# State-space stage with four records loaded ahead and sliced transfers, and attention that streams the values and drops the turn of its output

## The chip, the cores and the metric

The kernel runs on one NeuronCore of one Trainium2 chip. The metric is the device time of one launch in microseconds (us), taken as the median of the runs. Before the change it is 3350.86 us (three runs, 3345.94 to 3356.57).

## What is computed

One decoder block on x (1 x 2048 x 1024, float32): a modulation vector from c, one input projection, two token mixers that run on its output, a merge with an output projection, and a mixture of 32 experts. The change touches the two mixers and the tables that one of them reads.

```python
# attention: 8 heads of 64, three patterns (window, dilation) = (128, 1), (512, 4), (2048, 16)
s = einsum('bnqrhd,bnkrhd->bnrhqk', qb, kc) * head_dim ** -0.5 + bias   # 128 queries x 256 keys
m = max(s); p = exp(s - m); l = sum(p)
o = einsum('bnrhqk,bnkrhd->bnqrhd', p, vc) / l      # the three patterns are merged later by m and l
# state-space layer: 32 groups of 16 channels, 64 complex states each
h[t] = a_bar * h[t-1] + b_bar @ u[t]                # scan over 2048 tokens
y = gelu(real(c_mat @ h) + d_skip * u)
```

## The kernel before

The program is a list of stages with a barrier of all engines between them: `stage_modulation`, `stage_projection`, `stage_ssm`, `stage_attention`, `stage_branches`, `stage_mix`, then routing, experts and output. Everything is float32. Each `Ctx` holds the buffers and semaphores of a stage; where it closes, all engines meet, the semaphores are cleared, and all meet again (`Ctx.__exit__`, L78). The order of the work within a stage is written out by hand, engine by engine, and every wait is a semaphore count. All loads of these stages are issued by SyncE (SP), in program order; the stores of attention are issued by GpSimd (POOL).

**Tables.** The modulation stage builds, for each of the 32 groups of the state-space layer, a record in DRAM (`s_rec`, 128 rows of REC = 1408 floats): two 192-column pieces that map the input to states, 2 x 256 columns that map states to outputs (columns 384 to 895), and 2 x 256 columns of the short convolution inside a chunk (columns 896 to 1407). `spread_tables` (L390) completes the records by DRAM-to-DRAM copies: two of 2 MB (L396) and sixteen of 512 KB in rows of 1 KB (L399). SP issues them in the projection stage, at tile 1, ahead of that tile's store (L758) and of the load of tile 3 (L543).

**Projection** (L686). 16 token tiles, twice: once for the q, k, v, u columns (stored to `s_qkvu`, 2048 floats a token) and once for the gates. TensorE makes three 128x512 products for every k and column block. The raw weights come through four buffers of 128 x 1024 floats (`w_raw`, L538).

**State-space stage** (L1199). The 2048 tokens are 128 chunks of 16. SP loads all of u (4 MB, rows of 2 KB, L1243), the two rotation tables (2 MB each, L1245), `rho`, and then a record per group into four buffers (L1252); record n waits until the outputs of group n - 4 are in PSUM. Before record 28 it issues the three bias tables of attention (1 MB each, rows of 1 KB, `load_bias`, L530). For each group GpSimd gathers 256 columns of u (`ug`, L1268), TensorE turns them (L1278), ScalarE copies them out (`uT`, L1323), TensorE makes the states' inputs (`psB`, L1289), VectorE rotates, scans and rotates back (L1350 to L1360, `rot_sb` and `rho_sb` in it), TensorE adds the outputs (`psY`, L1297 to L1302) and ScalarE applies gelu into `y_chunks` (L1327). TensorE runs turn(n+1), states(n), outputs(n-1). After the last record SP issues the first two q/k and v tiles of attention, waits for group 31, and stores all of y (4 MB, rows of 2 KB, L1258); the stage ends when that has landed. The middle 24 groups run in a hardware loop.

**Attention** (L963). 48 units: 16 of each pattern, 128 queries and 8 heads in each. A unit has a previous key block (`has_prev`) in pattern 0 except its first unit, in three of four units of pattern 1, and never in pattern 2. A step m is one pair of heads, so there are 192 steps, 108 of them with a previous block. In a step TensorE runs, in this order: the scores of step m+2 (L1078), in the first two steps of the units of pattern 0 the turn of the next unit's q or k (L1059), the turn of the probabilities of step m (L1088), the values of step m-1 (L1103), and in the last step of a unit the turn of the output of the unit before (`turn_o`, L1067). The values product holds v (128 x 64) as the loaded operand and streams the turned probabilities (128 columns), so its output comes out turned, head dimension on partitions, in `ps_o`; the two heads of a step go to partitions 0 to 63 and 64 to 127. A float32 product is two instructions in the trace, a turn is one. ScalarE copies `ps_o` to `oT` (L1174), TensorE turns it back through `ps_qk` (L1067), VectorE copies it to `osb` (`evac_o`, L1153), and GpSimd stores it (L1048). `ps_qk` is one bank that the turns of q, k and output share, in the order of the list `order` (L991 to L995). VectorE's other work in a step is bias and maximum (L1144), and the copies of turned q and k (`evac_qk`, L1130); ScalarE's is exp (L1183) and the copy of the turned probabilities (L1195).

## Time and profile before

| What | us |
|---|---|
| median of three runs | 3350.86 |
| lowest, highest | 3345.94, 3356.57 |
| the profiled execution, its own time | 3348.11 |
| its span in the trace | 3346.3 |
| TensorE busy / weight loads | 2852.3 / 2200.2 |
| VectorE / ScalarE / GpSimd busy | 1748.0 / 1233.2 / 355.5 |
| state-space stage, from its first load to attention's first instruction | 976.1 to 1111.3 |
| attention, to its last store | 1111.3 to 1547.1 |
| mean granted TensorE clock | 0.903 |

All times in the trace count from the start of the span. Matmuls are pipelined: the duration of a group of them is from the start of the first to the end of the last, and the distance between the starts of two groups is what the first one costs. The granted clock is a share of 2.4 GHz, and it has two levels, 1.0 and 0.5.

### The profile page before, as it was taken

The numbers are of one execution on the slowest core, as the hardware profiler recorded it, in microseconds if no ns is written. First come the engines' busy times: TensorE is split into PE (matmuls) and PEld (weight loads), VectorE is DVE, ScalarE is ACT, GpSimd is POOL, SyncE is SP. The second block draws the span as 40 slices with busy tenths as digits, with TensorE's granted clock in tenths as the row PEclk, the third lists the DMA queues.
The fourth block names the chain that finished last, engine by engine and source line by source line (L and its number), as shares of the span: only waits on it lengthen the run. The fifth ranks groups of instructions, "written<-read, shape, count | busy, mean of one in ns | idle before, by whom it ended". The sixth has DMA issues, their size and how long they took to land. (4 is left out here: it accounts for less than half of the span.)

```text
span 3346.3 us, 43979 instructions
## 1 busy us (share of the span) xinstructions
PE 2852.3 (85%) x13938; PEld 2200.2 (66%) x13939; DVE 1748.0 (52%) x3553; ACT 1233.2 (37%) x2158; POOL 355.5 (11%) x477
## 2 busy tenths in 40 slices
PE   5788999999969899996998999598999999988930
PEld 2267787787858565554787887476777777766720
DVE  6753633425105464443775544656655655566746
ACT  0221012111102576654221332246454555455623
POOL 5501110111101000000000000100000100000024
PEclk9889999999989899955999999699999999988965
DMA  7763423212148431124454432558663657569768
GB/s 231 262 220 107 151 75 120 99 58 91 66 165 279 156 108 59 59 65 155 147 187 157 160 140 107 195 201 301 225 240 136 231 191 261 195 252 337 264 223 285
DMA packets 239034, 582.27 MB, mean 174 GB/s; under 512 B 39299, under 2 KB 74131, under 8 KB 232252
## 3 DMA queue, kind: packets, MB, share of 16 engines
q1 hardware_dynamic: 207932, 482.71, 41.3%
q0 software_dynamic: 19168, 65.43, 5.5%
q10 hardware_dynamic: 11808, 32.51, 2.4%
q8 instruction: 71, 1.16, 0.1%
q14 instruction: 55, 0.45, 0.0%
HBM read 446.98 MB, written 150.90 MB: 179 GB/s over the span
## 5 line engine op out<-in xcount | busy, mean ns | idle before, releaser
L857 PE MATMUL pso<-w_in_hi,h_hi 128*128 128x512 f32 x1024 | 410.9, 401 | 25.3 <-issue 12.2
L857 PE MATMUL pso<-w_in_lo,h_hi 128*128 128x512 f32 x1024 | 405.2, 396 | 0.0
L857 PE MATMUL pso<-w_in_hi,h_lo 128*128 128x512 f32 x1024 | 402.8, 393 | 0.0
L1984 DVE TENSOR_TENSOR w_lo<-w_lo,w_hi (+1 forms) x132 | 293.2, 2282 | 0.0
L1978 ACT ACTIVATE w_hi<-w_lo (+1 forms) x132 | 241.3, 1902 | 86.7 <-DMA w_lo<-in_w_dram 86.5
L857 PEld LDWEIGHTS pso<-w_in_hi,h_hi 128*128 128x128 f32 x1024 | 195.4, 191 | 68.6 <-issue 21.2
L2445 DVE TENSOR_TENSOR w_lo<-w_raw,w_hi 128x2048 fp32r<-128x2048 f32 x100 | 224.3, 2284 | 24.7 <-ACT w_hi L2403 24.5
L2359 PE MATMUL ps_g<-w_hi,xgT_hi 128*128 x400 | 179.8, 449 | 61.8 <-DVE w_lo L1984 51.6
L857 PEld LDWEIGHTS pso<-w_in_lo,h_hi 128*128 128x128 f32 x1024 | 194.9, 190 | 44.9
L857 PEld LDWEIGHTS pso<-w_in_hi,h_lo 128*128 128x128 f32 x1024 | 195.3, 191 | 42.1
L1183 ACT ACTIVATE probs<-probs,negmax 128x256 f32<-128x256 f32 (+1 forms) x384 | 173.2, 454 | 116.0 <-DVE negmax L1147 115.8
L2403 ACT ACTIVATE w_hi<-w_raw 128x2048 fp32r<-128x2048 f32 x100 | 185.5, 1906 | 0.0
L2340 PE MATMUL ps_y<-w_hi,actT_hi 128*128 128x512 f32 x400 | 161.8, 405 | 13.7 <-DVE w_lo L2445 13.7
L2359 PE MATMUL ps_g<-w_hi,xgT_lo 128*128 x400 | 173.0, 433 | 0.0
L1078 PE MATMUL ps_s<-kT_all,qT_all 64*128 64x256 f32 (+1 forms) x768 | 171.4, 530 | 1.4 <-DVE kT_all L1130 1.0
L2359 PE MATMUL ps_g<-w_lo,xgT_hi 128*128 x400 | 171.2, 428 | 0.0
L906 DVE TENSOR_SCALAR h_exact<-pst,acol,bcol 128x128 f32<-128x128 f32 x256 | 84.4, 401 | 155.8 <-PE pst L850 151.9
L2359 PE MATMUL ps_u<-w_hi,xgT_lo 128*128 x400 | 158.6, 396 | 0.0
L2359 PE MATMUL ps_u<-w_hi,xgT_hi 128*128 x400 | 158.5, 396 | 0.0
L2359 PE MATMUL ps_u<-w_lo,xgT_hi 128*128 x400 | 158.5, 396 | 0.0
L2340 PE MATMUL ps_y<-w_lo,actT_hi 128*128 128x512 f32 x400 | 156.8, 392 | 0.0
L2340 PE MATMUL ps_y<-w_hi,actT_lo 128*128 128x512 f32 x400 | 156.4, 391 | 0.0
(390 smaller groups left out, 5450.0 us busy)
## 6 DMA issues: line engine op xcount, KB each, us to landing
w_lo<-in_w_dram SPq DMA_DIRECT2D x64, 2048.0 KB, 14.5
w_raw<-in_w_dram SPq DMA_DIRECT2D x32, 2048.0 KB, 9.0
s_yb<-yo ACTq DMA_DIRECT2D x50, 512.0 KB, 4.6
wmod<-in_w_mod_dram SPq DMA_DIRECT2D x48, 512.0 KB, 5.6
rec<-s_rec SPq DMA_DIRECT2D x32, 704.0 KB, 4.2
xt<-in_x_dram SPq DMA_DIRECT2D x32, 512.0 KB, 5.5
w_raw<-in_w_in_dram SPq DMA_DIRECT2D x32, 512.0 KB, 5.5
s_qkvu<-proj_st SPq DMA_DIRECT2D x16, 1024.0 KB, 4.7
```

Of the source, the lines that this page charges most:

```text
L857: mm = nc.tensor.matmul(pso[n][:, :], a[b][:, k, :], w[:, k, cols], start=k == 0 and m == 0, stop=k == KD - 1 and m == 2)
L906: v.tensor_scalar(h[:, k, :], pst[k // 4][:, k % 4, :], g["acol"][:, 0, k:k + 1], g["bcol"][:, 0, k:k + 1], ALU.mult, ALU.add).then_inc(ht, 1)
L1078: mm = nc.tensor.matmul(slot(m, h)[:, (0 if has_prev(u) else P):], queries(u, lo, hi, j), keys(u, lo, hi, j), start=True, stop=True)
L1183: e = nc.scalar.activation(pr[m % 4][:, h, k0:], pr[m % 4][:, h, k0:], ACT.Exp, bias=nm[m % 4][:, h:h + 1], accum_out=osb[u % 4][:, AW + N ...
L1978: nc.scalar.activation(w13_piece(E["hi13"], side, j), w13_piece(E["lo13"], side, j).bitcast(F32), ACT.Copy).then_inc(E["hi_d"], 1)
L1984: v.tensor_tensor(w13_piece(E["lo13"], side, j), w13_piece(E["lo13"], side, j).bitcast(F32), w13_piece(E["hi13"], side, j), ALU.subtract). ...
L2340: mm = nc.tensor.matmul(psY[:, h, :], a[:, k, :], w[:, k, 512 * h:512 * h + 512], start=k == 0 and q == 0, stop=k == KE - 1 and q == 2)
L2359: mm = nc.tensor.matmul(o[:, :], xp[:, k, :], wp[:, ds(side, 1), m, k, :].rearrange("p a n -> p (a n)"), start=k == 0 and q == 0, stop=k = ...
L2403: nc.scalar.activation(w2_piece(w2h, j), w2_piece(w2r, j), ACT.Copy).then_inc(w2h_d[j], 1)
L2445: v.tensor_tensor(w2_piece(w2l, j), w2_piece(w2r, j), w2_piece(w2h, j), ALU.subtract).then_inc(w2l_d[j], 1)
```

## The change

- REC falls to 1280: the second convolution piece keeps only the 128 columns that are read. Eight of the sixteen copies of L399 move rows of 512 B instead of 1 KB.
- The four record buffers live from the modulation stage to the end of attention, in a `Ctx` of their own; `w_raw` is a view of them. Records 0 to 3 are loaded in the projection stage, at tile 17 of 32.
- In the state-space stage u and the rotation tables are loaded in four slices of 128 columns (u: rows of 512 B) and eight groups: slices 0 and 1 at the start, slice 2 behind record 6, slice 3 behind record 14. y is stored in four slices (rows of 512 B), behind records 12, 20 and 28 and at the end. The bias, q/k and v loads of attention are issued behind record 31. The loop is unrolled.
- In attention the values product holds the turned probabilities (128 x 128) and streams v (64 columns). Its output is not turned: VectorE copies `ps_o` straight to `osb`. `turn_o`, `oT` and its copy on ScalarE are gone. `evac_o(u-1)` stands behind the bias of the second step of unit u, ahead of `evac_qk`; the values of the first step of unit u wait for it.

```diff
-REC = 2 * 192 + 4 * 256
+REC = 2 * 192 + 3 * 256 + 128
...
-        sp.dma_start(rec[:, CH_S * r:CH_S * r + CH_S, 896 + 256 * k:1152 + 256 * k],
-                     kp[:, :, 256 - CH_S * s:512 - CH_S * s]).then_inc(g["t_st"], 16)
+        sp.dma_start(rec[:, CH_S * r:CH_S * r + CH_S, 896 + 256 * k:1152 + 128 * k],
+                     kp[:, :, 256 + 128 * k - CH_S * s:512 - CH_S * s]).then_inc(g["t_st"], 16)
...
+def record_buffers(c):
+    return {"rec": [c.sb(f"rec{b}", [P, REC]) for b in range(4)], "rec_in": [c.sem(f"rec_in{b}") for b in range(4)]}
+def load_record(sp, S, R, n):
+    sp.dma_start(R["rec"][n % 4][:, :], S["rec"][n]).then_inc(R["rec_in"][n % 4], 16)
...
-        "wr": [c.sb(f"w_raw{b}", [P, W_CHUNK]) for b in range(N_RAW)], ...
+        "wr": [R["rec"][b][:, 0:W_CHUNK] for b in range(N_RAW)], ...
...
+                    if known(u) and u == NT + 1:
+                        sp.wait_ge(w_lo, 4 * KD)
+                        sp.wait_ge(g["t_st"], 16 * (LC + 2))
+                        for n in range(4):
+                            load_record(sp, S, R, n)
...
-                def turn_o(u):
-                    pe.wait_ge(ot_d, u + 1)
-                    pe.wait_ge(t_ev, turned(f"o{u}") - 1)
-                    for n in range(NP_):
-                        mm = nc.tensor.transpose(ps_t[:, n, :], oT[u % 2][:, n, :], g["ident"][:, :])
-                    mm.then_inc(t_ps, 1)
...
                         if u:
-                            pe.wait_ge(ot_d, u)
+                            pe.wait_ge(o_ev, u)
                     pe.wait_ge(p_sb, m + 1)
                     has = has_prev(u)
-                    for w in range(0 if has else 1, 2):
-                        for h in range(2):
-                            hh = head(j, h)
-                            mm = nc.tensor.matmul(ps_o[HD * h:HD * h + HD, j, :], vv[(u - 1 + w) % 4][:, hh * HD:(hh + 1) * HD],
-                                                  pT[m % 2][:, h, w, :], start=not (has and w), stop=w == 1)
+                    for h in range(2):
+                        hh = head(j, h)
+                        for w in range(0 if has else 1, 2):
+                            mm = nc.tensor.matmul(ps_o[:, hh, :], pT[m % 2][:, h, w, :], vv[(u - 1 + w) % 4][:, hh * HD:(hh + 1) * HD],
+                                                  start=not (has and w), stop=w == 1)
...
                 def evac_o(u):
-                    v.wait_ge(t_ps, turned(f"o{u}"))
+                    v.wait_ge(pv, NP_ * u + NP_)
                     v.wait_ge(ex, NP_ * u + NP_)
-                    v.tensor_copy(osb[u % 4][:, 0:AW], ps_t[:, :, :].rearrange("p h d -> p (h d)")).then_inc(t_ev, 1)
+                    v.tensor_copy(osb[u % 4][:, 0:AW], ps_o[:, :, :].rearrange("p h d -> p (h d)")).then_inc(o_ev, 1)
...
                     bias_max(m)
-                    if j == 0 and u > 1:
-                        evac_o(u - 2)
+                    if j == 1 and u:
+                        evac_o(u - 1)
                     if j in (1, 2) and u + 1 < NT:
                         evac_qk(u + 1, j - 1)
...
-                def evac_oT(u):
-                    act.wait_ge(pv, NP_ * u + NP_)
-                    if u > 1:
-                        act.wait_ge(t_ps, turned(f"o{u - 2}"))
-                    nc.scalar.activation(oT[u % 2][:, :, :], ps_o[:, :, :], ACT.Copy).then_inc(ot_d, 1)
...
+                def load_slice(k):
+                    cols, gs = slice(P * k, P * k + P), slice(8 * k, 8 * k + 8)
+                    sp.dma_start(u[:, :, cols], uv[:, :, 3 * AW + P * k:3 * AW + P * k + P]).then_inc(u_in[k], 16)
+                    for n in range(2):
+                        sp.dma_start(rot[n][:, gs, :], S["rot"][n][:, gs, :]).then_inc(rot_in[k], 16)
+                def store_slice(k):
+                    sp.wait_ge(y_done, 8 * k + 8)
+                    sp.dma_start(yv[:, :, P * k:P * k + P], y[:, :, P * k:P * k + P]).then_inc(y_st, 16)
+                sp.dma_start(rho[:, :], S["rho"]).then_inc(rho_in, 16)
+                for k in range(2):
+                    load_slice(k)
+                for n in range(4, NG_S):
+                    sp.wait_ge(y_ps, n - 3)
+                    load_record(sp, S, R, n)
+                    if n in (6, 14):
+                        load_slice(n // 8 + 2)
+                    if n in (12, 20, 28):
+                        store_slice((n - 12) // 8)
                 sp.wait_ge(g["copies_st"], 16)
...
+                load_bias(sp, g, S)
                 for n in range(2):
                     load_qk(sp, g, S, n)
                     load_v(sp, g, S, n)
-                sp.wait_ge(y_done, NG_S)
-                sp.dma_start(S["y"].rearrange("(j s) n -> j s n", s=LC), y[:, :, :]).then_inc(y_st, 16)
-                sp.wait_ge(y_st, 16)
+                store_slice(3)
+                sp.wait_ge(y_st, 64)
```

## Rows read from the trace of the kernel before

**Rows 1.** The page, part 2: granted clock in 40 slices of 83.7 us.

```profile
PEclk9889999999989899955999999699999999988965
```

**Rows 2.** Timeline of the state-space stage's start (start, duration, engine, line, names, count).

```profile
976.10 0.65 SPq L1243 DMA_DIRECT2D u_chunks<-s_qkvu  x1
...
989.69 0.74 POOL L1268 COPY ug<-u_chunks 128x256 f32<-128x256 f32 x2 [58.40 <-DMA u_chunks<-s_qkvu]
...
1001.38 2.05 PE L1289 MATMUL psB<-uT,rec 128*128 128x128 f32 x8 [10.13 <-DMA rec<-s_rec]
```

**Rows 3.** Timeline, TensorE, one group of the loop in that stage.

```profile
1065.32 0.38 PE L1278 MATMUL psU<-ident,ug 128*128 128x128 f32 x2
1065.54 1.06 PE L1289 MATMUL psB<-uT,rec 128*128 128x128 f32 x8
...
1067.95 0.38 PE L1278 MATMUL psU<-ident,ug 128*128 128x128 f32 x2
```

**Rows 4.** Timeline of the same stage around record 28.

```profile
1068.83 4.27 SPq L530 DMA_DIRECT2D bias<-s_bias_copies  x3
...
1076.14 0.38 ACT L1327 ACTIVATE y_chunks<-psY 128x256 f32 x1 [1.97 <-PE psY L1302]
...
1088.88 0.38 ACT L1327 ACTIVATE y_chunks<-psY 128x256 f32<-128x256 f32 x1 [12.08 <-PE psY L1302]
```

**Rows 5.** Timeline: the last store of the stage, and attention's first instruction.

```profile
1099.00 0.33 SPq L1258 DMA_DIRECT2D s_y<-y_chunks  x1
1111.33 1.28 ACT L1183 ACT_TABLE_LOAD   x1 [12.35 <-PEq L82]
```

**Rows 6.** DMA issues of the page: KB each, median us from issue to landing.

```profile
rec<-s_rec SPq DMA_DIRECT2D x32, 704.0 KB, 4.2
...
s_y<-y_chunks SPq DMA_DIRECT2D x1, 4096.0 KB, 11.1
```

**Rows 7.** Windows: engine busy times, granted clock, DMA share, GB/s (u load; bias load).

```profile
985.00:990.00 5.00, 0.00 (x0) 0.00 (x0) 0.00 (x0) 0.00 (x0) 0.31 (x1) 0.50 1.08 414
1077.00:1081.00 4.00, 0.00 (x0) 0.00 (x0) 0.00 (x0) 0.00 (x0) 0.00 (x0) 0.82 1.10 358
```

**Rows 8.** Timeline of the projection stage: the sixteen copies, and the next turn of x.

```profile
222.42 31.09 SPq L399 DMA_DIRECT2D s_rec<-s_kpad  x16
...
270.15 1.97 PE L850 MATMUL pst<-ident,xt 128*128 128x128 f32 x8 [10.32 <-DVE xt L899]
```

**Rows 9.** Timeline, GpSimd: stores of attention's output, one per unit.

```profile
1133.90 0.56 POOL L1048 DMA_DIRECT2D s_o<-osb  x1 [57.12 <-DVE osb L1153]
...
1259.51 0.54 POOL L1048 DMA_DIRECT2D s_o<-osb  x1 [8.45 <-DVE osb L1153]
...
1408.79 0.54 POOL L1048 DMA_DIRECT2D s_o<-osb  x1 [8.61 <-DVE osb L1153]
...
1438.26 0.54 POOL L1048 DMA_DIRECT2D s_o<-osb  x1 [7.56 <-DVE osb L1153]
...
1537.14 0.54 POOL L1048 DMA_DIRECT2D s_o<-osb  x1 [8.45 <-DVE osb L1153]
```

**Rows 10.** Timeline, TensorE and VectorE, steps of a unit of pattern 0.

```profile
1226.70 0.66 PE L1103 MATMUL ps_o<-probsT,v 128*64 128x128 f32 x8
1227.29 0.70 PE L1078 MATMUL ps_s<-kT_all,qT_all 64*128 64x256 f32 x4
1227.92 0.66 PE L1088 MATMUL ps_p<-ident,probs 128*128 128x128 f32 x4
...
1230.90 0.66 PE L1067 MATMUL ps_qk<-ident,oT 128*128 128x128 f32 x4
...
1231.60 0.69 DVE L1153 COPY osb<-ps_qk 128x512 f32<-128x512 f32 x1 [2.41 <-PE ps_qk L1067]
...
1232.43 0.63 PE L1059 MATMUL ps_qk<-ident,qk 128*128 128x128 f32 x4 [0.24 <-DVE osb L1153]
```

**Rows 11.** Windows of line L656 in the modulation stage: matmuls with one streamed column.

```profile
101.40:103.40 2.00, 1.87 (x16) 1.86 (x16) 0.99 0.98 276
```

**Rows 12.** Timeline, TensorE, end of a unit of pattern 2 at the lower clock.

```profile
1453.48 0.69 PE L1103 MATMUL ps_o<-probsT,v 128*64 128x128 f32 x4
1454.11 1.11 PE L1067 MATMUL ps_qk<-ident,oT 128*128 128x128 f32 x4
1455.15 0.81 PE L1078 MATMUL ps_s<-kT_all,qT_all 64*128 64x128 f32 x4
```

More of the change, by code:

```diff
@@ L530, in load_bias, with projection_buffers @@
         sp.dma_start(g["bias"][:, p, :, :], view).then_inc(g["bias_in"], 16)
-def projection_buffers(c):
+def record_buffers(c):
+    return {"rec": [c.sb(f"rec{b}", [P, REC]) for b in range(4)], "rec_in": [c.sem(f"rec_in{b}") for b in range(4)]}
+def load_record(sp, S, R, n):
+    sp.dma_start(R["rec"][n % 4][:, :], S["rec"][n]).then_inc(R["rec_in"][n % 4], 16)
+def projection_buffers(c, R):
     return {
         "x": [c.sb(f"xt{b}", [P, D]) for b in range(2)], "x_in": [c.sem(f"x_in{b}") for b in range(2)],
-        "wr": [c.sb(f"w_raw{b}", [P, W_CHUNK]) for b in range(N_RAW)], "w_ld": [c.sem(f"w_raw_in{b}") for b in range(N_RAW)],
+        "wr": [R["rec"][b][:, 0:W_CHUNK] for b in range(N_RAW)], "w_ld": [c.sem(f"w_raw_in{b}") for b in range(N_RAW)],
     }
@@ L683, in _, with stage_projection @@
                 v.wait_ge(vstep, 6)
-def stage_projection(nc, g, A, S, B):
+def stage_projection(nc, g, A, S, B, R):
     HW, NWR = W_CHUNK, N_RAW
@@ L975, in stage_attention @@
         osb = [c.sb(f"osb{b}", [P, AW + 2 * NH]) for b in range(4)]
-        oT = [c.sb(f"oT{b}", [P, NP_, P]) for b in range(2)]
         tick = c.sb("tick", [P, 4])
@@ L1119, in _ @@
                         values(m - 1)
-                    if j == 3 and u:
-                        turn_o(u - 1)
                 values(NP_ * NU - 1)
-                turn_o(NU - 1)
             @block.vector
@@ L1186, in _ @@
                         e.then_inc(ex, 1)
-                    if j == 1 and u:
-                        evac_oT(u - 1)
                     if m:
@@ L1204, in stage_ssm @@
         y = c.sb("y_chunks", [P, LC, SW])
-        rec = [c.sb(f"rec{b}", [P, REC]) for b in range(4)]
+        rec, rec_in = R["rec"], R["rec_in"]
         ug = [c.sb(f"ug{b}", [P, LC, CH_S]) for b in range(2)]
@@ L1212, in stage_ssm @@
         psY = [c.ps(f"psY{b}", [P, LC, CH_S]) for b in range(2)]
-        u_in, rec_in = c.sem("u_in"), [c.sem(f"rec_in{b}") for b in range(4)]
+        u_in = [c.sem(f"u_in{b}") for b in range(4)]
         ugd, utp, utd = c.sem("ug_done"), c.sem("uT_psum"), c.sem("uT_done")
@@ L1217, in stage_ssm @@
         rot, rho = [c.sb(f"rot_sb{n}", [P, NG_S, NC]) for n in range(2)], c.sb("rho_sb", [P, NG_S])
-        rot_in = c.sem("rot_in")
+        rot_in, rho_in = [c.sem(f"rot_in{b}") for b in range(4)], c.sem("rho_in")
         def known(n):
@@ L1227, in groups @@
         def groups(eng, body):
-            for q in range(4):
-                body(q, q, 0)
-            with eng.Fori(1, NG_S // 4 - 1) as i:
-                for q in range(4):
-                    body(4 * i + q, q, i)
-            for q in range(4):
-                body(NG_S - 4 + q, q, NG_S // 4 - 1)
+            for n in range(NG_S):
+                body(n, n % 4, n // 4)
         with nc.Block() as block:
@@ L1297, in outputs @@
                     nc.tensor.matmul(o, uT[q][:, 0, :], rec[q][:, 896:1152], start=True, stop=False, skip_group_check=True)
-                    nc.tensor.matmul(o[:, P:], uT[q][:, 1, :], rec[q][:, 1152 + P:1408], start=False, stop=False,
+                    nc.tensor.matmul(o[:, P:], uT[q][:, 1, :], rec[q][:, 1152:1280], start=False, stop=False,
                                      skip_group_check=True)
```

44 lines of the change are left out of this document (18 added, 26 removed).

## The prediction

> **What bounds the kernel now.** I read the clock row first, then the timeline of the two stages, the page's list of DMA issues, and windows for rates. The state-space stage is bound by transfers at its two ends and by TensorE between them. Its first load is issued at 976.10, GpSimd starts at 989.69 when all of u is there, and the first states start only at 1001.38, released by record 0, which lies behind 8 MB in the same queue [rows 2]. Then a group costs 1067.95 - 1065.32 = 2.63 us of a full TensorE [rows 3]. At group 27 the outputs stop: 12.74 us instead of 2.63, because record 28 lies behind 3 MB of bias [rows 4]. The end is a store of 11.1 us [rows 5, 6]. Attention is bound by TensorE: groups start one behind the other [rows 10]. A unit of pattern 0 costs (1259.51 - 1133.90)/14 = 8.97 us, four units of pattern 1 cost (1408.79 - 1259.51)/4 = 37.3, and the last eleven units shown cost (1537.14 - 1438.26)/11 = 8.99 [rows 9]: those have half the matmuls and cost as much, since the granted clock is at its lower level (1.2 GHz) from about 1435 on [rows 1, 12].
>
> **Spread copies.** SP needs 31.09 us for sixteen copies, 1.94 each, and the x tile behind them leaves TensorE idle for 10.32 us [rows 8]. Eight of them carry half the bytes in as many rows. A 1 KB row costs 16 x 1024 B / 358 GB/s = 46 ns on each of 16 engines, a 2 KB row 16 x 2048 / 414 = 79 ns [rows 7]; the straight line through both gives about 30 ns for 512 B, bounded by 23 (by bytes) and 46 (by rows). At 30/46 eight copies save 8 x 1.94 x 0.35 = **5 us** of that gap; bounds 0 and 7.8. The four early records (2.6 MB) and their two waits stand at projection tile 17, behind that tile's x load; the tile's 96 products of 512 columns cover them, and w_raw is by then read out. Without that cover each would cost its 4.2 us of landing [rows 6].
>
> **Start of the state-space stage.** u slice 0 is 128 rows of 512 B per engine: 3.8 us at 30 ns, plus a fixed 2.4 (a record lands in 4.2 [rows 6], of which 0.72 MB at 400 GB/s is 1.8). It lands near 983.0; gather, turn and copy take 1.6, so states start near 984.6, against 1001.38: **-16.8**. Rotation slice 0 (1 MB, 2.5 us) lands in the two microseconds that the first states need.
>
> **Bias moved behind record 31.** The hole of 12.74 - 2.63 = 10.1 us goes, with the slow group behind it (it runs at the lower clock) about **-10.6** [rows 3, 4].
>
> **What is late next.** Record n is asked for when outputs of n - 4 end, and is needed two groups later, 5.3 us; it lands in 4.2 now. Behind record 6 come 3.8 + 2.5 us of slices. Record 7 is asked for 2.6 us later: 1.6 + 6.3 - 2.6 = 5.3 still queued, its own 1.6 and 2.4 fixed make 9.3, a stall of 4.0; the same behind record 14: **+8.0**, and about 1.5 each for a lower clock after the idle time, +3.0. Records 13, 21 and 29 have a y slice ahead: 1.6 + 3.8 - 2.6 + 1.6 + 2.4 = 6.8, +1.5 each, **+4.5**. Sum of the stalls +15.5; below, 0 if reads and stores overlap fully; above, 46 ns a row adds 2.1 us at seven places (start, two loads, three stores, end), +15.
>
> **End of that stage.** From record 31 on are queued 1.6 (record), 8.8 (bias, 3.15 MB at 358 GB/s), 3.9 (q/k, v), then the last y slice 3.8 and 2.4. The last gelu comes 10.1 after record 31's issue, so y lands 10.4 after it, against 11.1 now: **-0.7**. The smaller records and the unrolled loop I cost at nothing: TensorE covers both. The stage sums to -16.8 - 10.6 + 15.5 - 0.7 = **-12.6**. One more context is closed after attention: 12.33 - 11.1, about **+1.2** [rows 5, 6].
>
> **Attention, the values product.** With a previous block it is eight instructions; the group lasts 0.66 and the next starts after 0.59, that is duration less 0.07 [rows 10]. So eight instructions of 128 columns run at (0.66 - 0.27)/7 = 0.055 us each: the two heads' halves of the array run beside one another. After the change each instruction loads 128 x 128 and streams 64 columns. No row has that shape at the higher clock; the nearest is L656, the same load with one column: sixteen in 1.87, (1.87 - 0.25)/15 = 0.108 [rows 11], and with 128 columns (1.06 - 0.27)/7 = 0.113 [rows 3]. Both bounds meet, so I take 0.112: a step's values last 7 x 0.112 + 0.22 = 1.00 and cost 0.93. The shift of array shape between turn and values goes: in rows 3 full-size products follow a turn after 0.22 = 2 x 0.11 with no gap, so a turn of four costs 0.43. Turn and values: 1.17 to 1.36, **+0.19** a step. Without a previous block: half of each, 0.74 to 0.70, -0.04. The Trainium skill speaks against this edit: "TensorEngine Tiling (Array Packing)", Performance Considerations, sends an operand of up to 64 streamed columns to the loaded side with two-fold column tiling, which is the form before. The trace agrees on the product itself (0.055 against 0.112); by that rule alone, the whole values group doubled and no drain won back, the sum would be some 45 us higher.
>
> **Attention, the rest.** turn_o goes: 0.59 a unit [rows 10], 1.04 at the lower clock [rows 12], and ScalarE's copy with it. In pattern 0 the wait of 0.28 at L1059 goes, and a larger one comes: VectorE copies q only behind evac_o(u-1), which waits for the values of the step before. Values end 1.00 after their start, 0.04 and 0.61 for evac_o, 0.69 and 0.11 for q, while TensorE is ready after 0.93 + 0.63 (scores): a wait of 0.9 at the turn of k. A unit of pattern 0: 4 x 0.19 - 0.59 - 0.28 + 0.9 = +0.79, 14 units **+11**. Pattern 1, four units: 12 x 0.19 - 4 x 0.04 - 4 x 0.59, less a wait of 0.3: -0.6, **-2.4**. Pattern 2: four warm units at 7.4 [rows 9] lose 0.16 + 0.59 each, -3.0; twelve at the lower clock: a turn of two costs 0.43 instead of 0.62, values 3 x 0.213 + 0.37 - 0.07 = 0.94 instead of 0.62, so 4 x 0.13 - 1.04 = -0.5 each, **-6**. The chain at the very end is 1.5 shorter. Attention: 11 - 2.4 - 9 - 1.5 = **-2**. It waits for no store: the four osb buffers stand.
>
> **Sum.** -5 - 12.6 + 1.2 - 2 = -18.4 against the profiled execution's 3348.11 (span 3346.3): 3329.7; the median of the runs lies 2.7 above it, so **3332**. What a measurement of this kernel can tell from no change is about 0.3%, 10 us: faster means under 3341, slower over 3361.
>
> **Rivals.** (a) *The clock falls in pattern 1.* Pattern 2 shows TensorE fully occupied at 1.2 GHz for over 100 us [rows 1, 9]; after the change patterns 0 and 1, which now hold 2.4 GHz, do another mix of work than any stretch of this trace. For it: the fall in pattern 2 came with TensorE occupied. Against: patterns 0 and 1 never fell in 300 us. Price: turn and values of a step with previous block at the lower clock are 0.85 + 7 x 0.213 + 0.30 = 2.64 against 1.36, +1.28, or +5.1 a unit; it overtakes the gain from the fourth such unit on. From the middle of pattern 1: +36, **3368**; from its start, with the units without a block: +72, 3404. Chance 0.20, and 0.04 for a whole attention at 1.2 GHz, over 3480 (fifteen units more at +5.1). (b) *The clock holds in pattern 2*: twelve units at 7.4 - 0.75 = 6.6 instead of 8.5, -22, **3310**. For it: no copy through ScalarE delays the values any more; against: that it fell before. Chance 0.12. (c) *Short rows cost by number, or the sliced transfers overflow the queue*: +15 to +25, **3352**: the stage gains nothing. For it: DMA already works at a share of 1.08 and more in saturated stretches [rows 7]. Chance 0.12. (d) *The early records alone do nothing*, because u ends its wait behind them: so it is costed above, by u slice 0, and has no chance of its own.
>
> **How the numbers follow.** Forecast 0.52, spread 3315 to 3348 by its bounds; (a) 0.24, (b) 0.12, (c) 0.12. Faster: 0.43 of the forecast's share, all of (b), 0.02 of (c), 0.01 of (a): 0.58. Within 0.3%: 0.09 + 0.08 + 0.01 = 0.18. Slower: 0.22 + 0.02 = 0.24. The range 3302 to 3384 takes in (b), (c) and a fall in the later half of pattern 1, and leaves out the earlier falls.
>
> **What would show it.** First states some 8.5 us after the stage's first load and not 25.3; no hole at record 28; holes of about 4 us at groups 7 and 15 released by records; L1103 at 0.11 an instruction; waits of 0.9 at the turn of k, released by VectorE; units of 9.8 in pattern 0; PE idle at tile 2 of the projection 5 us shorter. Wrong would be: values at 0.055 an instruction; a granted clock of 0.5 before pattern 2; states still released by a record at the start.

## The result, and the profile after

The changed kernel takes 3306.9 us (median of 20 runs), the kernel before 3348.55 us in as many: ratio 0.987, 95% interval 0.9863 to 0.9877, a gain of 42 us, more than twice what was forecast. The profiled execution of after took 3306.9 us (span 3305.2) against 3348.11. In two of the 20 runs after took 3351 us, with a mean granted clock of 0.908 where the others have 0.920 and more.

The page of after, part 2, the granted clock in 40 slices:

```profile
PEclk9889999999999899997999998798999999999965
```

The two 5s [rows 1] are gone (there now stand 9 and 7 in their place): pattern 2 of attention ran at the upper level. That is the sign which the forecast had listed for its rival (b).

Timeline of after: the sixteen copies, the turn of x that waited for the tile behind them, and the start of the state-space stage.

```profile
219.72 27.62 SPq L399 DMA_DIRECT2D s_rec<-s_kpad  x16
...
261.27 1.80 PE L865 MATMUL pst<-ident,xt 128*128 128x128 f32 x8 [3.92 <-DVE xt L914]
...
967.61 0.63 SPq L1232 DMA_DIRECT2D u_chunks<-s_qkvu  x1
...
973.61 0.74 POOL L1265 COPY ug<-u_chunks 128x256 f32<-128x256 f32 x2 [51.12 <-DMA u_chunks<-s_qkvu]
...
975.23 2.07 PE L1286 MATMUL psB<-uT,rec 128*128 128x128 f32 x8
```

The copies took 3.5 us less, the idle time behind them fell by 6.4 [rows 8], and the first load of the stage is issued 8.5 us earlier (976.10 in [rows 2]). The first states start 7.6 us after it, not 25.3, and wait for no record.

TensorE in the same stage: the states that were late. (The trace names no releaser for them; turn and copy of the same group were done before, so what is left is the semaphore of the record.)

```profile
999.04 2.04 PE L1286 MATMUL psB<-uT,rec 128*128 128x128 f32 x8 [5.15 <-issue]
1018.65 1.50 PE L1286 MATMUL psB<-uT,rec 128*128 128x128 f32 x8 [2.06 <-issue]
1028.00 1.13 PE L1286 MATMUL psB<-uT,rec 128*128 128x128 f32 x8 [2.18 <-issue]
1045.73 1.13 PE L1286 MATMUL psB<-uT,rec 128*128 128x128 f32 x8 [1.70 <-issue]
1069.90 1.13 PE L1286 MATMUL psB<-uT,rec 128*128 128x128 f32 x8 [1.69 <-issue]
```

They are groups 7, 13, 15, 21 and 29: behind the slices at records 6 and 14, and behind the y slices. The distances between the 32 states sum to 99.8 us; 31 groups of 2.63 would be 81.5, so all stalls together cost 18.3.

The end of the stage, and attention: GpSimd's stores of the output, one per unit.

```profile
1079.56 0.52 SPq L1238 DMA_DIRECT2D s_y<-y_chunks  x1
...
1091.16 1.28 ACT L1178 ACT_TABLE_LOAD   x1 [11.63 <-PEq L82]
...
1117.50 0.54 POOL L1060 DMA_DIRECT2D s_o<-osb  x1 [9.44 <-DVE osb L1155]
...
1255.48 0.54 POOL L1060 DMA_DIRECT2D s_o<-osb  x1 [8.02 <-DVE osb L1155]
...
1412.54 0.54 POOL L1060 DMA_DIRECT2D s_o<-osb  x1 [5.69 <-DVE osb L1155]
...
1504.62 0.54 POOL L1060 DMA_DIRECT2D s_o<-osb  x1 [4.39 <-DVE osb L1155]
```

From its first load to attention's first instruction the stage takes 123.55 us, not 135.23 [rows 2, 5]: -11.7. Attention takes 413.5, not 435.8. By VectorE's first instruction of each unit it divides so:

| Stretch | before | after | difference |
|---|---|---|---|
| first instruction to unit 0 | 4.8 | 4.8 | 0 |
| pattern 0, 16 units | 138.8 | 152.9 | +14.1 |
| pattern 1, 16 units | 149.3 | 151.1 | +1.7 |
| pattern 2, 15 units | 127.7 | 94.9 | -32.9 |
| last unit and last store | 15.1 | 9.8 | -5.3 |

In the steady run of pattern 0 a unit costs 9.99, by the distance between VectorE's first instructions of two units, against 8.97 before [rows 9]. The mean of units 1 to 14, the first of which is shorter, is 9.86 against 8.83; the expectations below use these means. Four units of pattern 1 cost 37.74, against 37.3; a unit of pattern 2 costs 6.23 on average, against 7.1 at the upper level of the clock and 8.99 at the lower. By stretches, the state-space stage begins 8.5 us earlier and is 11.7 shorter, attention is 22.3 shorter, and what follows is 1.4 longer: together the 41 us between the two profiled executions.

TensorE and VectorE in a unit of pattern 0 of after:

```profile
1192.39 0.66 PE L1093 MATMUL ps_p<-ident,probs 128*128 128x128 f32 x4
1192.89 1.00 PE L1108 MATMUL ps_o<-v,probsT 128*128 128x64 f32 x8
1193.82 0.70 PE L1083 MATMUL ps_s<-kT_all,qT_all 64*128 64x256 f32 x4
...
1196.43 0.69 DVE L1155 COPY osb<-ps_o 128x512 f32<-128x512 f32 x1 [2.79 <-PE ps_o L1108]
1197.03 0.68 DVE L1132 COPY qT_all<-ps_qk 128x512 f32<-128x512 f32 x1
...
1197.86 0.63 PE L1071 MATMUL ps_qk<-ident,qk 128*128 128x128 f32 x4 [0.84 <-DVE qT_all L1132]
```

The values last 1.00 and cost 0.93, as forecast; the turn of four ahead of them costs 0.50 and not 0.43. (Behind another turn it does cost 0.43 in this trace, 1194.95 to 1195.38; the 0.50 is that of the first turn behind the scores, which load 64 rows.) The turn of k waits 0.84 for the copy of q, which stands behind VectorE's copy of the output, as forecast (0.9).

### The profile page after: what moved, and what is told of

The parts are those of the page before. It is cut to its first block and busy times, and to the rows that moved or that the text cites. A ratio compares the mean times of both kernels' runs of the same rounds, so it can differ in the third digit from the quotient of the medians.

```text
span 3305.2 us, 43070 instructions
## 1 busy us (share of the span) xinstructions
PE 2824.7 (85%) x13746; PEld 2248.5 (68%) x13747; DVE 1748.3 (53%) x3553; ACT 1217.2 (37%) x2110; POOL 355.8 (11%) x477
## 5 line engine op out<-in xcount | busy, mean ns | idle before, releaser
L1108 PE MATMUL ps_o<-v,probsT 128*128 128x64 f32 x1200 | 157.0, 268 | 0.0
```

The costliest lines, as they stand in the source:

```text
L1108: mm = nc.tensor.matmul(ps_o[:, hh, :], pT[m % 2][:, h, w, :], vv[(u - 1 + w) % 4][:, hh * HD:(hh + 1) * HD], start=not (has and w), stop= ...
```

## The experiments

**First: which half of the change won what, and which holds the clock.** e1 is after with the whole function stage_attention of before, e2 is before with that of after. The core of e1's edit:

```diff
-            mm = nc.tensor.matmul(ps_o[:, hh, :], pT[m % 2][:, h, w, :], vv[(u - 1 + w) % 4][:, hh * HD:(hh + 1) * HD],
+            mm = nc.tensor.matmul(ps_o[HD * h:HD * h + HD, j, :], vv[(u - 1 + w) % 4][:, hh * HD:(hh + 1) * HD],
...
+                    if j == 3 and u:
+                        turn_o(u - 1)
...
+                    if j == 1 and u:
+                        evac_oT(u - 1)
```

> The changed kernel with the attention of before (its turn of the output, its values product). Theory A (the clock of pattern 2 was won back by the edit in attention): attention takes its 436 us of before, the granted clock falls to 0.5 in the last two thirds of pattern 2 as it did, its units there cost 8.9 to 9.0 us, and the total is 3348.5 less what is gained outside attention, 18 to 20 us: 3328 to 3331. Theory B (the clock held because the stages ahead of attention are shorter or busier in another way): units of pattern 2 cost 7.1 to 7.4 all through, and the total is about 3310.

> The kernel of before with the attention of after alone. Theory A: the clock holds in pattern 2, attention takes 413 us, the total is 3348.5 - 22 = 3326 or so, and this gain and that of the run without the attention's edit add up to the whole 42 within 4 us. Theory B: the clock falls, attention takes 434 to 437, total 3346 to 3350.

Measured: 3335.0 us (ratio 0.9948, 0.9931 to 0.9966), and 3320.0 (0.9915, 0.9898 to 0.9932). Gains of 14 and 29 add up to 43, where 18 to 20 and 22 had been expected. The clock went with the edit in attention: mean clocks 0.902 to 0.905 in the four runs of the first, 0.916 to 0.919 in those of the second, units of pattern 2 at 8.99 and 6.23. Theory A holds. The page of e1, part 2, has the two 5s of [rows 1] at their old place:

```profile
PEclk8789999999999899955999998698999999999965
```

**Second: which part of the edit in attention.** Each of the next three takes one piece back. e3 has the old operands, with the output stored unturned; e7 puts only a turn back on TensorE; e10 does both.

The first hunk is that of e3 and e10, the second that of e7 and e10:

```diff
-    mm = nc.tensor.matmul(ps_o[:, hh, :], pT[m % 2][:, h, w, :], vv[(u - 1 + w) % 4][:, hh * HD:(hh + 1) * HD],
+    mm = nc.tensor.matmul(ps_o[HD * h:HD * h + HD, j, :], vv[(u - 1 + w) % 4][:, hh * HD:(hh + 1) * HD],
+                          pT[m % 2][:, h, w, :],
...
     values(m - 1)
+    if j == 3 and u >= NT:
+        for n in range(NP_):
+            nc.tensor.transpose(ps_t[:, n, :], g["ident"][:, :], g["ident"][:, :])
```

> After, but the values product has v on the loaded side and the probabilities streamed as before; the output is left unturned (what is stored is the turned form, so the turn of the output is what this kernel leaves out). Theory A1 (the turn of the output on TensorE and ScalarE's copy ahead of it were what let the clock fall): clock 1.0 in pattern 2; a step with a previous block costs 0.19 less than after, so units of pattern 0 cost 0.76 less (9.2), those of pattern 2 about the same as after, 6.2 + 4 x 0.04 = 6.4; attention 413 - 14 x 0.76 - 12 x 0.76 + 14 x 0.16 = 396; total 3306.9 - 17 = 3290. Theory A2 (the operand form of the values decides): the clock falls in pattern 2, its units there cost about 7.9, total 3305 to 3310.

> After, with a turn of four blocks (of the identity, into the bank that the turns of q and k have left; read by nobody) put back on TensorE behind the values of each fourth step in patterns 1 and 2, at the place of the old turn of the output; no copy on ScalarE or VectorE. Theory A1 (it is TensorE's own extra work that lets the clock fall): the clock falls to 0.5 in pattern 2 and the total is 3306.9 + 32 x 0.43 + 12 x 2 = 3340 to 3350. Theory A2 (the values' form decides, or ScalarE's copy did): the clock stays at 1.0, units of pattern 2 cost 6.22 + 0.43 = 6.65, total 3306.9 + 32 x 0.43 = 3321.

> The kernel with the old values product and no turn of the output, with a turn of four blocks (of the identity, read by nobody) put back on TensorE behind the values of each fourth step in patterns 1 and 2: TensorE does all that it did before, and what is still missing is ScalarE's copy of the output and the wait for it. Left out: the turn of the output itself. Theory A3 (the clock falls where TensorE does the old values product and the turn together): clock 0.5 in pattern 2 as before, units 8.5 to 8.9 there, total 3278.6 + 32 x 0.45 + 12 x 2.4 = 3322. Theory A4 (ScalarE's copy or its wait is part of it): the clock stays at 1.0, units of 6.07 + 0.45 = 6.52, total 3278.6 + 14.4 = 3293.

Measured: e3 3278.6 us (3290 expected), units 8.99 in the steady run of pattern 0, 34.60 for four in pattern 1, 6.08 in pattern 2; e7 3320.7, units of 6.67; e10 3297.4, units of 6.66. The clock held in all twelve runs (0.921 to 0.925). So neither the turn on TensorE (e7), nor the old operands (e3), nor both (e10) let it fall: A2 of e3, A1 of e7 and A3 of e10 fall, and A4 stays, which looks away from TensorE's work to its waits. Two prices come with it. The new operands cost 3306.9 - 3278.6 = 28 us over the old ones with the output left turned; a turn of four costs 0.44 (e7) to 0.58 (e10) a unit.

**Third: the wait.** TensorE of before in pattern 2, while the clock is still up:

```profile
1421.35 0.66 PE L1067 MATMUL ps_qk<-ident,oT 128*128 128x128 f32 x4
...
1423.42 0.80 PE L1078 MATMUL ps_s<-kT_all,qT_all 64*128 64x128 f32 x4
1424.34 0.44 PE L1088 MATMUL ps_p<-ident,probs 128*128 128x128 f32 x2
1425.18 0.44 PE L1103 MATMUL ps_o<-probsT,v 128*64 128x128 f32 x4 [0.40 <-ACT probsT L1195]
...
1428.48 0.66 PE L1067 MATMUL ps_qk<-ident,oT 128*128 128x128 f32 x4
...
1434.88 0.69 PE L1088 MATMUL ps_p<-ident,probs 128*128 128x128 f32 x2
```

A unit costs 1428.48 - 1421.35 = 7.13. In each but the first TensorE idles 0.40 at the values and 0.19 at the turn ahead of them (0.92 behind the scores instead of 0.73), and in the first 0.40 alone; at 1434.88 a turn of two lasts 0.69 and not 0.44: the lower level. The loss has two causes in a row. VectorE copies the output in the first step of a unit and stands there for a turn that TensorE has yet to do, so the next maxima are late; ScalarE then has the exponential, the copy of oT and the copy of the probabilities behind one another:

```profile
1422.05 0.69 DVE L1153 COPY osb<-ps_qk 128x512 f32<-128x512 f32 x1 [1.90 <-PE ps_qk L1067]
...
1424.19 0.58 ACT L1174 ACTIVATE oT<-ps_o 128x512 f32<-128x512 f32 x1
1424.67 0.37 ACT L1195 ACTIVATE probsT<-ps_p 128x256 f32<-128x256 f32 x1
```

After the fall TensorE waits for nothing any more. A window of before (PE, PEld, DVE, ACT and POOL busy, granted clock, DMA share, GB/s):

```profile
1450.00:1540.00 90.00, 90.00 (x442) 51.48 (x440) 33.99 (x250) 50.13 (x212) 5.40 (x10) 0.50 0.17 55
```

e12 and e14 put only ScalarE's copy back, into after and into e10.

```diff
+    if j == 1 and u > NT:
+        act.wait_ge(pv, NP_ * u)
+        nc.scalar.activation(spare[:, :, :], qT[:, :, 0:P], ACT.Copy)
...
```

> After, with one ScalarE copy of 128x512 (of queries, read by nobody) put back in each unit of patterns 1 and 2 at the old place of the output's copy, between the exponential of the second step and the copy of the turned probabilities, behind the same wait for the values. Theory I (the wait of 0.40 that this copy gave TensorE in every unit of pattern 2 is what the clock fell with): TensorE waits about 0.4 at the values again and the clock falls to 0.5 in pattern 2; total 3330 to 3345. Theory J (the copy alone is not enough with the new values product, which loads the array longer): the wait comes back, units of 6.22 + 0.4 = 6.6 at clock 1.0; total 3306.9 + 15 x 0.4 = 3313.

> Old values product, turn of four blocks back on TensorE, and a ScalarE copy of 128x512 back at its old place, all as in before, but copy and turn work on queries and on the identity, and the output is copied by VectorE from the values' bank. Left out: the turn of the output itself. Theory I: units of pattern 2 cost 7.1 while the clock is up, with a wait of 0.4 at the values, and the clock falls to 0.5 in pattern 2; total 3320 to 3335. Rival (what is turned, or VectorE's place, matters): the clock stays at 1.0, units 7.1, total 3297.4 + 15 x 0.45 = 3304.

Measured: the copy alone brought no wait back: units of pattern 2 cost 6.23 in e12, and 6.66 in e14, which ran in 3294.8 us at 0.921 and 0.924. So none of these theories got its test: ScalarE's copy alone does not make the wait. (VectorE's stand alone was not run. e12's total is told below.)

**Fourth: the wait taken away, and given back.** e15 is the kernel before with one line moved:

```diff
-    if j == 0 and u > 1:
+    if u > 1 and j == (0 if u <= NT else 2):
         evac_o(u - 2)
```

> Before, with one edit: in patterns 1 and 2 VectorE copies the turned output of two units ago in the third step of a unit, where the turn has long been done, and not in the first, where it stands waiting for the turn just behind. All work stays. Theory I (the clock falls with the repeated wait of 0.40 of TensorE for ScalarE, which comes of that stand): no wait at the values, units of pattern 2 cost 6.66, the clock stays at 1.0; total 3348 - 11 x 2.3 - 4 x 0.45 = 3321. Rival K (the clock falls with the work itself, the old product and a turn of real data, wait or not): the clock falls to 0.5 at about 1420 and the total is 3345 to 3349.

Measured: 3311.4 us, ratio 0.9882 (0.9859 to 0.9906), mean clocks 0.918 to 0.920. TensorE of e15 in pattern 2:

```profile
1426.73 0.66 PE L1067 MATMUL ps_qk<-ident,oT 128*128 128x128 f32 x4
...
1429.51 0.44 PE L1088 MATMUL ps_p<-ident,probs 128*128 128x128 f32 x2
1429.92 0.44 PE L1103 MATMUL ps_o<-probsT,v 128*64 128x128 f32 x4
...
1433.21 0.66 PE L1067 MATMUL ps_qk<-ident,oT 128*128 128x128 f32 x4
```

All work of before is there, with real data; the wait is not, a unit costs 6.48, and the clock holds in all four runs. Rival K falls; theory I had the clock right and the time 10 us too long (3321). One moved line gives 40 us, nearly what the whole change gives. (After itself idles 0.18 at one turn in each unit of 6.23, and not at all at the values.)

The other direction: e17 is e14 with VectorE standing again. e16 is the same on e12, where the wait is for pv at NP_ * u - 1 as there is no turn; in e19 VectorE's copy reads ps_t and not qT, and the next turn waits for it.

```diff
     bias_max(m)
+    if j == 0 and u > NT:
+        v.wait_ge(dm, u - NT)
+        v.tensor_copy(spare_v[:, :, :], qT[:, :, 0:P])
...
```

> The run with all but the output, and in the first step of each unit of patterns 1 and 2 a VectorE copy of 128x512 that waits for the turn just behind, as before had it. Left out: the turn of the output itself. Theory I: the wait of 0.40 is back, units 7.1 while the clock is up, and the clock falls in pattern 2 (units 8.9 to 9.0), total 3294.8 + 15 x 0.45 + 12 x 1.9 = 3324. Rival K: units 7.1 and the clock stays at 1.0, total 3302.

> After, with ScalarE's copy back and in the first step of each unit of patterns 1 and 2 a VectorE copy of 128x512 that waits for the values two steps back. No turn, new values product. Theory I, if the wait alone decides: a wait of 0.3 to 0.4 at the values in pattern 2 and a clock of 0.5 there, total 3330 or more. Theory I', if the new product's longer loads hold the clock all the same: units 6.6, clock 1.0, total 3306.9 + 6 = 3313.

> The run with the wait back and old values, but VectorE's waiting copy now reads the bank that the turn wrote (0.69 long, as in before) and not a tile of SBUF (0.43), and the next turn waits for it. All data turned is still the identity; left out: the turn of the output itself. Theory L (the clock falls with the size of what TensorE loses in a unit): the wait at the values stays 0.4 and a second gap of 0.2 ahead of the turn comes, units 7.1 as in before, and the clock falls to 0.5 in pattern 2: total 3300 + 12 x 1.9 = 3320 to 3325. Rival M (what is turned or copied matters, not the wait): units of 7.1 at clock 1.0, total 3303 to 3306.

Measured: e17 3300.0 us, two runs at 0.923 and 0.926; e16 3336.0, seven runs at 0.888 to 0.906; e19 3330.7, three at 0.902 to 0.905. TensorE of e17, whose clock holds:

```profile
1424.83 0.44 PE L1096 MATMUL ps_p<-ident,probs 128*128 128x128 f32 x2
1425.66 0.44 PE L1111 MATMUL ps_o<-probsT,v 128*64 128x128 f32 x4 [0.38 <-ACT probsT L1201]
```

of e16, whose first wait in patterns 1 and 2 is this one:

```profile
1409.41 0.44 PE L1095 MATMUL ps_p<-ident,probs 128*128 128x128 f32 x2
1410.21 0.63 PE L1110 MATMUL ps_o<-v,probsT 128*128 128x64 f32 x4 [0.36 <-ACT probsT L1196]
...
1412.99 0.69 PE L1095 MATMUL ps_p<-ident,probs 128*128 128x128 f32 x2
```

and of e19, where a second unit with the longer loss ends at the lower level:

```profile
1388.62 0.65 PE L1132 MATMUL ps_qk<-ident 128*128 128x128 f32 x4
...
1392.49 0.44 PE L1111 MATMUL ps_o<-probsT,v 128*64 128x128 f32 x4 [0.44 <-ACT probsT L1203]
...
1395.79 0.66 PE L1132 MATMUL ps_qk<-ident 128*128 128x128 f32 x4
...
1398.77 0.44 PE L1096 MATMUL ps_p<-ident,probs 128*128 128x128 f32 x2
1399.65 0.69 PE L1111 MATMUL ps_o<-probsT,v 128*64 128x128 f32 x4 [0.44 <-ACT probsT L1203]
```

A unit of 7.17 with idle times of 0.44 and 0.19, as in before, though all that this turn works on is the identity: the clock falls, as theory L had it, and the total is 6 us above its range. Rival M falls. e17 idles 0.38 a unit (6.90) from the second unit of pattern 2 on and keeps the clock: its 3300.0 is the time of its rival K, and theory I, for which the return of the wait was enough, missed there. e16 shows that the new product does not protect, and that the wait need not recur: one wait of 0.36 came ahead of the fall.

By the view's idle times e16 and e17 lose alike. By the distances between starts they do not: e16's unit takes 6.60, which is 0.66 more than four of its tightest steps of 1.485; for the old product four steps of 1.465 and a turn of 0.585 make 6.44, and e17's unit is 0.46 above it, before's 0.69, e19's 0.73. So the falls go with the larger losses among these, but e16's is a single unit. And the size of a loss does not decide by itself: TensorE waits 0.84 in every unit of 9.99 in pattern 0 of after, and its clock stayed at 1.0 there.

e19's trace has one more fall, in pattern 1:

```profile
1278.54 0.44 PE L1111 MATMUL ps_o<-probsT,v 128*64 128x128 f32 x4 [0.36 <-ACT probsT L1203]
```

```profile
1280.00:1285.00 5.00, 5.00 (x24) 2.57 (x22) 1.07 (x7) 2.24 (x8) 0.00 (x0) 0.52 0.02 8
1290.00:1295.00 5.00, 5.00 (x36) 3.00 (x36) 1.09 (x7) 4.01 (x13) 0.00 (x0) 1.00 0.07 29
```

It too follows a wait of 0.36, and the clock came back after some 7 us, with TensorE busy without a gap meanwhile; the same wait at 1317.80 and 1355.18 was followed by no fall, nor was the wait of 0.33 that pattern 1 of before has in every fourth unit. In all traces that fall in patterns 1 or 2 a wait for the turned probabilities ended at most 3 us earlier: the first such wait of the pattern in e16 and in pattern 1 of e19, the second of pattern 2 in e1, e6, e9 and e19, the fourth in before. So in these traces and patterns the falls need the waits, which the moved line shows too; after which of them the clock falls stays open.

The Trainium skill ("TensorE: Matmul & The Clock Gate", section "A second HAM failure mode: psum-queue depth-cycling") tells of a kernel in which short idle times between groups of matmuls make the clock go back and forth. The traces agree on the fall, with idle times of 0.2 to 0.4 us. On the return they differ: it came after some 7 us in pattern 1 of e19, and not within the 100 us that followed the fall in pattern 2 of before.

**Fifth: what the fall costs elsewhere.** e12's eight runs lie from 3303.6 to 3374.9: four under 3311 at 0.920 to 0.924, four above 3341 at 0.888 to 0.910. The profiled one took 3351.6. A window of it in pattern 0:

```profile
1120.00:1200.00 80.00, 78.73 (x338) 64.32 (x335) 24.80 (x120) 29.84 (x91) 2.16 (x4) 0.50 0.18 54
```

In the other traces the clock is up soon after attention starts; here it stayed at the lower level for some 100 us of pattern 0, where e12's code is after's, and a unit there cost 17.27 and not 9.99. Pattern 2 ran at 6.23 all the same. The other three long runs of e12 left no trace. This can be what after's two runs of 3351 us are, at 0.908; no trace of these two exists, so that stays an inference.

**Sixth: the records' spread copies alone.**

```diff
-REC = 2 * 192 + 4 * 256
+REC = 2 * 192 + 3 * 256 + 128
...
```

> Before, with the shorter records alone (eight copies of 1 KB rows are of 512 B rows, the products read them there). My term of the sum: the sixteen copies take 5 us less (26.1), the idle time at the second x tile 5.3 instead of 10.3, total 3348.5 - 5 - 1 = 3343. Rival: copies take what they take by number of rows, 31 us, and total 3348.

Measured: 3344.0 us, ratio 0.9984 (0.9968 to 0.9999). The wait for x:

```profile
262.02 1.27 PE L850 MATMUL pst<-ident,xt 128*128 128x128 f32 x8 [4.12 <-DVE xt L899]
```

It was 10.32 [rows 8]: 6.2 saved, 5 forecast, though the sixteen copies themselves take 28.7 us and not 26.1, only 2.4 less than in before. The state-space stage's first load comes at 968.2 in this trace. In four traces with the long records it is at 974.1 to 976.1 (middle 975.2), in fifteen with the short ones and the early records at 962.5 to 973.0 (middle 968.8): 6.5 us between the middles, and the 8.5 between the two profiled executions hold some scatter. The total is 5 us less by the ratio, with an interval from 0 to 11. In this trace some 4 us of the gain were given back in pattern 2, for the clock fell at 1410 and not at 1435, and each unit there at the lower level costs 1.9 more. e1's trace gives back as much (1402). It need not be the earlier attention that does it: in e9, below, attention starts within 4 us of before's and the clock falls at 1415.

**Seventh: the stalls behind the slices.** e5 issues a later u slice and the halves of its rotation behind separate records, e8 gives the slices a queue of their own (GpSimd's).

The first hunk is e5's, the second e8's:

```diff
-    if n in (6, 14):
-        load_slice(n // 8 + 2)
+    if n % 8 in (6, 0, 2) and 6 <= n <= 18:
+        load_slice((n - 6) // 8 + 2, ((n - 6) % 8 // 2,))
...
+    if n in (4, 12):
+        k = n // 8 + 2
+        pool.dma_start(u[:, :, P * k:P * k + P], uw[:, :, 3 * AW + P * k:3 * AW + P * k + P]).then_inc(u_in[k], 16)
...
+    if n in (12, 20, 28):
+        k = (n - 12) // 8
+        pool.wait_ge(y_done, 8 * k + 8)
+        pool.dma_start(yw[:, :, P * k:P * k + P], y[:, :, P * k:P * k + P]).then_inc(y_st, 16)
```

> After, with the later slices issued in parts: u slice behind record 6 (14), the two rotation halves behind records 8 and 10 (16 and 18). Theory Q (a record is late by what stands ahead of it in its queue): holes of 6.9 behind slice 2 and of 3.9 and 2.4 behind slice 3 shrink to about 1.5 each, the stage gets 8 to 10 us shorter (124 to 115), total 3297 to 3299. Rival R (the stage is limited by the bytes of all its transfers in that stretch, not by their order): the idle time moves to other groups and the stage stays at 122 to 125, total 3304 to 3308.

> After, with u and rotation slices 2 and 3 and the first three y slices issued by GpSimd in its own queue, records alone in SyncE's. Theory Q: records no longer stand behind them but share the engines with them: a record then takes up to 2 x 1.6 + 2.4 = 5.6 us to land where 5.3 are at hand, so the holes go but for some tenths; stage 111 to 114, total 3294 to 3297. Rival R: the holes stay (the engines serve both queues' bytes, 2 MB more in 6 us), stage 122 to 126; or GpSimd's own issuing holds up its gathers and the stage is longer than 124.

Measured: e5 3301.8 us (0.9844, 0.982 to 0.9868), e8 3305.3 (0.9859, 0.9838 to 0.988). TensorE's waits in e5:

```profile
999.05 1.13 PE L1287 MATMUL psB<-uT,rec 128*128 128x128 f32 x8 [2.71 <-issue]
1017.52 1.13 PE L1287 MATMUL psB<-uT,rec 128*128 128x128 f32 x8 [2.44 <-issue]
1044.44 1.13 PE L1287 MATMUL psB<-uT,rec 128*128 128x128 f32 x8 [2.74 <-issue]
1069.93 2.05 PE L1287 MATMUL psB<-uT,rec 128*128 128x128 f32 x8 [2.54 <-issue]
```

The wait at group 7 went from 5.15 to 2.71, but those behind the y slices grew, and the states still take 99.1 us from first to last (99.8). The stage takes 120.0 us here, and 115.7 and 117.0 in the traces of e13 and e18, where it is the same code; in eleven traces with after's code it takes 122.1 to 128.0, in the mean 125.3. So it is between 5 and 10 us shorter (7.8 between the means), where theory Q wanted 8 to 10; the total of e5 is 5 us below after's. In e8 the states take 95.9 and the stage 120.8: theory Q wanted 111 to 114. Order within the queue is a part of the stalls, not the whole; what holds the rest is open.

**Eighth: the new wait in pattern 0, and better versions.**

```diff
+    if j in (1, 2) and u + 1 < NT:
+        evac_qk(u + 1, j - 1)
     if j == 1 and u:
         evac_o(u - 1)
-    if j in (1, 2) and u + 1 < NT:
-        evac_qk(u + 1, j - 1)
```

> After, with VectorE's copy of q placed ahead of its copy of the output in each second step. Theory W (the wait at the turn of k is q's copy standing behind the output's copy, which waits for the values): the wait of 0.84 at the turn of k goes, the output's copy is done 0.7 after the values end and the next values start 1.6 after it, so nothing takes its place: a unit of pattern 0 costs 9.0 and not 9.86, 14 units give 12 us, total 3295. Rival: the wait only moves to the next values product (which needs the output's bank) or to the turn of q: a unit stays at 9.6 to 9.9, total 3303 to 3308.

> After with both edits that won: VectorE's copy of q ahead of the output's, and the later slices issued in parts. They touch different stages, so the gains should add: 12 in attention, 3 in the state-space stage, total 3306.9 - 15 = 3292, ratio to before 0.983. Rival: an earlier or later start of attention changes the clock there, total 3300 or more.

> After's state-space stage with the slices spread, and the attention of before with the output's copy placed later in patterns 1 and 2 (old values product, output turned). If theory I holds: units of 8.83 in pattern 0, 37.0 to 37.3 for four in pattern 1, 6.66 in pattern 2, so attention takes 16 x (9.87 - 8.83) + 4 x 0.4 - 16 x 0.44 = 11 less than after's: total 3301.8 - 11 = 3291, even with the best version so far (3287). If rival K holds: 3330 or more.

Measured: e4 3298.3 us (0.9839, 0.9821 to 0.9857); the mean of units 1 to 14 is 9.00 (9.11 in the steady run), as theory W had it, and nothing took the wait's place. Of the 12 us, 9 reached the total. e13, with e5's edit too, 3287.3 (0.9817, 0.9797 to 0.9837). e18 keeps the old product and turn, with e15's moved line, on e5's stage: 3290.0 (0.9815, 0.9791 to 0.9839), a mean unit of 8.83 in pattern 0, 36.95 for four in pattern 1, and 6.48. The two are equal within what can be told, and both beat before and after.

**Ninth: the price of the old product.**

```diff
-    for w in range(0 if has else 1, 2):
-        for h in range(2):
-            hh = head(j, h)
+    for h in range(2):
+        hh = head(j, h)
+        for w in range(0 if has else 1, 2):
```

> Before, with the values product issued head by head (both blocks of one head, then both of the other) and not block by block. If two instructions in a row that load the two halves of the array run beside one another, the eight instructions of a step with a previous block (0.66) now change halves once instead of three times and last (8 passes at 0.11, less one overlap) about 0.9: +0.25 a step, 108 steps, total 3348.5 + 27 = 3375. Rival (0.055 is what a product with 64 loaded columns costs wherever it stands): 0.66 as before, total 3348.

Measured: 3347.5 us in one run. TensorE of this kernel:

```profile
1200.28 0.67 PE L1103 MATMUL ps_o<-probsT,v 128*64 128x128 f32 x8
```

0.67, where [rows 10] has 0.66. Two halves of the array need not follow each other; 0.055 us is what an instruction with 64 loaded columns and 128 streamed costs wherever it stands.

## Why the prediction missed

The time, 3306.9, is inside the range and on the right side of no change; the gain is more than twice the forecast.

- **The step that failed** is "twelve at the lower clock", the -6 for pattern 2: the forecast let the clock fall as before. Measured, every unit but the first costs 6.23, and pattern 2 gives -32.9 over fifteen units where -9 stood for sixteen. This is rival (b), which had 0.12, and whose unit (6.6) was still too dear. The reading behind it took "TensorE fully occupied at 1.2 GHz" [rows 1, 9] for the fall's setting. It was its result: e15, e16 and e19 show that the fall belongs to the stretch ahead of it, in which TensorE waits for ScalarE at the values; e17, with 0.38 a unit and no fall, shows that such a wait does not always bring it. The 0.40 at L1103 stood in the trace just ahead of 1435, and the change removes both copies that make it; the forecast named ScalarE's in (b) and not VectorE's stand. That (b)'s total of 3310 lies so near 3306.9 is in part luck: dearer units in patterns 0 and 1 (+7) were offset by cheaper ones in pattern 2, a shorter end of attention (-5.3, forecast -1.5) and an earlier start of the state-space stage (-8.5, forecast -5).
- **Attention at the upper level** was too cheap by some 7 us: a step with a previous block costs +0.25, not +0.19 (e3 against after: 9.99 - 8.99 = 1.00 a unit), for the first turn behind the scores costs 0.50, where the forecast took the 0.43 of a turn behind a turn. Pattern 0 gave +14.1 (+11 forecast), pattern 1 +1.7 (-2.4), and a step without a block costs 0.04 more and not less (6.23 - 6.08 = 0.15 a unit, after against e3).
- **The wait of 0.9 at the turn of k** was right in place, cause and size (0.84); e4 proves the cause.
- **The values product**: size right (1.00 and 0.93), reason wrong. The forecast put the old form's 0.055 down to the two heads' halves running beside one another; e9 refutes that. The new form costs 28 us (e3), where the forecast's own terms give 108 x 0.19 - 84 x 0.04 = 17; but e3 leaves out the turn that the old form needs, and with it e18 and e13 are level.
- **State-space stage**: -12.6 forecast, -11.7 between the two profiled executions. Over all traces with either code the means are 134.2 (five) and 125.3 (eleven), so that the stage's own gain is nearer to -8.9. Start: -17.7 by the first states (7.6 after the first load, 25.3 before) against -16.8. Stalls: 18.3 against 15.5; the distances give 6.9 at groups 7 and 8 (5.5 forecast, with the 1.5 for a lower clock), 6.3 at 13 to 15 (7.0), and 1.9 and 3.0 at 21 and at 28 and 29 (1.5 each). End: y's last slice to attention's first instruction 11.6, the sum of 10.4 and 1.2.
- **Spread copies**: -5 forecast, -6.2 alone at the wait for x (e6). In e6's trace some 4 of it were given back at the clock's fall; with the clock held it counts.
- **Rival (a)** came in a form that the forecast had not: not in pattern 1 but, in e12's trace, at the start of pattern 0, and in some executions only. Its price was too low: a unit of pattern 0 costs 7.3 more at the lower level (17.27 - 9.99), where +5.1 stood.

## What to carry to other kernels

Look for the cause of a stretch at the lower clock in what stands ahead of it: here it was a small wait just before the fall, and moving the copy that made it, before anything was rewritten, gave nearly the whole gain. An in-order engine that waits for work its partner has yet to do delays all behind it; place each copy where its input has long been done. A gain of a few us is hard to read while a later stage's clock falls earlier in one execution than in another, so settle the clock first.

## What was not expected of the hardware

- The lower clock level can last with TensorE fully busy: after before's fall it was busy 90.00 of 90 us and the clock stayed at 0.50. It can also end so: in pattern 1 of e19 the clock was back at 1.0 after some 7 us without a gap.
- One wait of 0.36 us was all that patterns 1 and 2 had ahead of the fall in e16, and pattern 1 ahead of its fall in e19; the fall in pattern 2 set in after the second wait of 0.4 in e1, e6, e9 and e19, and after the fourth in before.
- A wait of 0.84 us in each unit of 9.99 in pattern 0 of after, and of 0.38 in each unit of 6.90 in e17, did not bring the clock down.
- The price of a small fp32 product goes by its loaded columns: 64 loaded and 128 streamed cost 0.055, 128 loaded and 64 streamed 0.112. The Trainium skill ("TensorE: Matmul & The Clock Gate", section "Step-by-step: what each phase is for") says that the time of a load scales with its columns; these rows agree.
